# Router, ranking and first gather, taken token tile by token tile, in a two-layer decoder trunk

## The chip, the cores and the metric

The kernel runs on one core of one Trainium2 chip. The metric is the device time in microseconds (us) of one execution; several executions are taken and their median is quoted. Matrix products run on TensorE (PE in the profile, its weight loads PEld), elementwise work on VectorE (DVE), ScalarE (ACT) and GpSimd (POOL), and transfers are issued by SyncE (SP) and others.

## The reference

A sequence of 256 tokens with 1024 channels, float32, passes two layers. Layer 0 is a recurrent block (RG-LRU) and a dense SwiGLU; layer 1 is a causal Conformer convolution module and a mixture of experts with 8 experts, of which each token uses two. Every mixer is preceded by an RMSNorm and added to the residual. What this case is about is the end of the convolution module and the start of the mixture:

```python
def conformer_conv_module(h, ...):
    ...
    u = jax.nn.silu(layer_norm(u, ln_g, ln_b))
    return jnp.einsum("bsn,nd->bsd", u, w_pw2) + b_pw2

def moe_swiglu(h, router, w_gate_up, w_down):
    logits = (hf @ router).astype(jnp.float32)
    vals, idx = lax.top_k(logits, TOP_K)
    weights = jax.nn.softmax(vals, axis=-1)
    gates = jnp.sum(jax.nn.one_hot(idx, N_EXPERTS) * weights[..., None], axis=1)
    for e in range(N_EXPERTS):
        y = y + gates[:, e:e + 1] * swiglu(hf, w_gate_up[e], w_down[e])
```

Here `hf` is the RMSNorm of the residual, with a gain per channel. SwiGLU is `(silu(h @ gate) * (h @ up)) @ down` with 3584 hidden channels.

## The kernel before

**Precision.** Large products are made in three passes. Each float32 operand is split in a rounded part ("hi", format fp32r) and a remainder ("lo"): hi x lo, lo x hi, hi x hi (`passes`, L1383; its three matmuls are L1386 to L1388). ScalarE makes the hi part of the weights (`split_hi`, L429, instruction L435), VectorE the lo part (`split_lo`, L810, instruction L814).

**Weight units.** All weights come as units of 1 MB (128 x 2048), numbered through the whole program: six slots `raw` for what DMA brings, three slots `w_hi` and `w_lo` for split units. A unit takes 12 products of 512 columns on TensorE (24 where both token tiles need it). SyncE loads unit n once unit n-6 has its remainder (`lo_ready`, L269). ScalarE rounds unit n once TensorE has used up unit n-3 (`units_used`, L434). VectorE makes remainders in the order of its own program. "Unit 1" of the change is the second unit of the experts, U_MOE + 1.

**Order.** Each engine has one instruction stream, written out by hand in its own block (`block.tensor`, `block.vector` and so on); an engine runs its stream strictly in order and waits on semaphores. No planner orders anything.

**The stretch around the change, as it was.** (1) `token_major` (L1593) makes the last product of the convolution module, four units, result in banks 0 to 3: 96 products; of the last two units first the left half of the channels for both tiles, then the right half. (2) VectorE adds it to the residual `res` (`add_residual`, L1089) with `split_lo(U_MOE + 1)` between the halves. (3) ScalarE squares the residual for the mean (L440), VectorE adds up (`mean_square`, L820), GpSimd takes the power -1/2 (`rstd`, L342). Behind that same GpSimd instruction all constants of the ranking are made (L366 to L381). (4) TensorE transposes `res` (L1397), ScalarE copies that to `routed_t` (L620), TensorE makes the logits with the router stationary and 256 tokens moving (L1600), ScalarE copies them out (L624), TensorE turns them (L1605), and VectorE multiplies by `rstd`, ranks the 8 logits of each token by comparing each with each (L1106 to L1123). (5) TensorE counts, with a triangular matrix, the chosen tokens ahead of each token (L1610 to L1614), VectorE makes of that the slot in the expert's list and the 0/1 matrix `pick` (L1131 to L1154). (6) VectorE makes the normalised tokens `normed_f` (L1096), ScalarE and VectorE split them in `xs_hi` and `xs_lo`, and `gather_first` (L1654) collects the tokens of expert 0 with 32 matmuls; ScalarE (L637) and VectorE (L1165) split the result in `xe_hi`, `xe_lo`. (7) The first expert products follow. 21 spare matmuls that compute nothing (`keep_clock`, L1440, instruction L1444) stand in the waits of (4) and (5).

**Behind it.** `step(e, j)` (TensorE L1679) makes block j of expert e: gate (two units), the turn of the last block's hidden rows (L1490), up (two units), down of the last block (two units). In `step(0, 1)` TensorE also looks up the tokens of expert 1 (`find_source`, L1665), for which VectorE must have made their `pick` (L1154), and VectorE then writes the row numbers (`source`); GpSimd fetches those rows from `xn_rows`, which it has stored from `normed_f` (L387). ScalarE's Exp for the softmax is L628, its Silu L644; VectorE's `hidden` is L1172, and `find_rows` L1197 to L1208.

Of the kernel before, what the change touches and what calls it, by code (L numbers as in the profile page):

```python
# [28 lines left out]
P = 128  # L29
# [50 lines left out]
def build(nc, A, out):  # L80
    ctx = ExitStack()
    with ctx:
# [36 lines left out]
        with ExitStack() as s:  # L119
# [6 lines left out]
            logit_rows = sb("logit_rows", [NE, SEQ], F32, s)  # L126
# [6 lines left out]
            with ExitStack() as s2:  # L133
                routed_t = sb("routed_t", [P, 4, NC], F32, s2)
            ye_hi = sb("ye_hi", [P, D], F32R, s)
            ye_lo = sb("ye_lo", [P, D], F32R, s)
            zeros = sb("zeros", [P, NC], F32R, s)
            iota = sb("iota", [P, 2 * P], F32, s)
# [4 lines left out]
            cmp_gt = sb("cmp_gt", [P, TT, NE, NE], F32, s)  # L143
            cmp_eq = sb("cmp_eq", [P, TT, NE, NE], F32, s)
# [61 lines left out]
        router_landed, router_ready, logit_rows_r = sem("router_landed"), sem("router_ready"), sem("logit_rows_r")  # L206
# [22 lines left out]
        xg, ye = normed_f[:, 0, :], normed_f[:, 1, :]  # L229
        yr = [t[:, :, :].rearrange("p k n -> p (k n)").bitcast(F32) for t in (xt_hi, xt_lo)]  # L230
# [101 lines left out]
        def _(pool):  # L332
# [21 lines left out]
            def roots_by_tile(first):  # L354
                for t in range(TT):
# [9 lines left out]
            root_of_var(2)  # L365
            nc.gpsimd.memset(zeros[:].bitcast(F32), 0.0).then_inc(consts, 1)  # L366
            nc.gpsimd.memset(ones[:], 1.0).then_inc(pool_step, 1)
            nc.gpsimd.memset(earlier[:], 1.0).then_inc(pool_step, 1)
            nc.gpsimd.iota(iota[:], [[1, 2 * P]], base=0, channel_multiplier=0,
# [8 lines left out]
            nc.gpsimd.iota(tokens[:], [[P, TT], [0, 2]], base=0, channel_multiplier=1,  # L378
                           allow_small_or_imprecise_dtypes=True).then_inc(consts, 1)
            nc.gpsimd.iota(base_row[:], [[0, TT], [P, NE]], base=-WIDE * P, channel_multiplier=0,  # L380
                           allow_small_or_imprecise_dtypes=True).then_inc(consts, 1)  # L381
            pool.wait_ge(consts, 7)
# [34 lines left out]
        def _(act):  # L417
# [194 lines left out]
            split_hi(U_MOE), split_hi(U_MOE + 1)  # L612
            act.wait_ge(res_ready, 3)
            half_squares(0, normed_f)
            for b in range(4):
                if b == 2:
                    act.wait_ge(res_ready, 4)
                    half_squares(1, normed_f)
                act.wait_ge(xr_t, b + 1)
                nc.scalar.activation(routed_t[:, b, :], ps[:, 4 + b, :], ACT.Copy).then_inc(xr_out, 1)  # L620
            act.wait_ge(xs_ready, 1)
            nc.scalar.activation(xs_hi[:, 0, :], normed_f[:, 0, :], ACT.Copy).then_inc(xs_hi_r, 1)
            act.wait_ge(logits_t, 1)
            nc.scalar.activation(logit_rows[:, :], ps[0:NE, 0, 0:SEQ], ACT.Copy).then_inc(logit_rows_r, 1)  # L624
            act.wait_ge(xs_ready, 2)
            nc.scalar.activation(xs_hi[:, 1, :], normed_f[:, 1, :], ACT.Copy).then_inc(xs_hi_r, 1)
            act.wait_ge(lmax_r, 1)
            nc.scalar.activation(gate[:, :, :], gate[:, :, :], ACT.Exp).then_inc(exp_l, 1)  # L628

            def wide_pass(first):  # L630

                def tokens_in(n):
                    if not isinstance(n, int) or n > 0:
                        act.wait_ge(units_used, RAW * (NB * n - 1) + first + 2)
# [41 lines left out]
                tokens_in(0)  # L676
                split_hi(first + 3), split_hi(first + 4)
# [36 lines left out]
            def crowd_pass(first):  # L714
# [4 lines left out]
                def tokens_in(n):  # L719

                    if not isinstance(n, int) or n > 0:
                        act.wait_ge(units_used, RAW * (NB * n - 1) + first + 2)
                    for h in range(2):
                        act.wait_ge(c_gathered, 2 * n + h + 1)
                        nc.scalar.activation(xe_hi[:, 4 * h:4 * h + 4, :].rearrange("p k n -> p (k n)"),
                                             ps[:, 6 + h, :], ACT.Copy).then_inc(c_xe_hi_r, 1)
# [74 lines left out]
        def _(dve):  # L801
# [287 lines left out]
            add_residual(U_MOE, 0, between=U_MOE + 1)  # L1089


            mean_square(3)
            dve.wait_ge(rstd_ready, 3)
            dve.wait_ge(grow_landed, 16)
            for t in range(TT):
                nc.vector.scalar_tensor_tensor(out=normed_f[:, t, :], in0=res[:, t, :], scalar=rstd[:, t:t + 1],  # L1096
                                               in1=grow[:, :], op0=ALU.mult, op1=ALU.mult).then_inc(xs_ready, 1)
            def rest_tokens(t):
                dve.wait_ge(xs_hi_r, t + 1)
                nc.vector.tensor_tensor(xs_lo[:, t, :], normed_f[:, t, :], xs_hi[:, t, :].bitcast(F32), ALU.subtract).then_inc(xs_lo_r, 1)  # L1100

            rest_tokens(0)
            dve.wait_ge(consts, 10)
            dve.wait_ge(logits_t, 2)
            for t in range(TT):
                ins = nc.vector.tensor_scalar(logit[:, t, :], ps[:, 1, t * NE:(t + 1) * NE], rstd[:, t:t + 1], None, ALU.mult)  # L1106
            link(ins)

            for t in range(TT):
                other = logit[:, t:t + 1, :].broadcast_to([P, NE, NE])  # L1110
                own = logit[:, t, :].unsqueeze(2).broadcast_to([P, NE, NE])
                nc.vector.tensor_tensor(cmp_gt[:, t, :, :], other, own, ALU.is_gt)
                ins = nc.vector.tensor_tensor(cmp_eq[:, t, :, :], other, own, ALU.is_equal)
            link(ins)
            for t in range(TT):
                ins = nc.vector.tensor_tensor(cmp_eq[:, t, :, :], cmp_eq[:, t, :, :], earlier[:, :, :], ALU.mult)
            link(ins)
            link(nc.vector.tensor_tensor(cmp_gt[:, :, :, :].rearrange("p t a b -> p (t a b)"),
                                         cmp_gt[:, :, :, :].rearrange("p t a b -> p (t a b)"),
                                         cmp_eq[:, :, :, :].rearrange("p t a b -> p (t a b)"), ALU.add))  # L1120
            link(nc.vector.tensor_reduce(rank[:, :, :].rearrange("p t e -> p (t e)"),
                                         cmp_gt[:, :, :, :].rearrange("p t a b -> p (t a) b"), AX.X, ALU.add))
            nc.vector.tensor_scalar(chosen[:, :, :], rank[:, :, :], 1.5, None, ALU.is_lt).then_inc(ranked, 1)  # L1123
            link(nc.vector.tensor_reduce(small[:, 0:TT], logit[:, :, :], AX.X, ALU.max))
            nc.vector.tensor_tensor(gate[:, :, :], logit[:, :, :], small[:, 0:TT].unsqueeze(2).broadcast_to([P, TT, NE]),
                                    ALU.subtract).then_inc(lmax_r, 1)
            rest_tokens(1)

            link(nc.vector.memset(slot[:, :, NE:NE + 1], -1.0))
# [756 lines left out]
```

## Time and profile before

| | us |
|---|---|
| median of 3 runs | 1506.87 (1506.35 to 1510.42) |
| profiled execution, its own time | 1507.2 |
| its span, first to last instruction | 1505.2 |
| mean granted TensorE clock, share of full | 0.995 |

The span is what the trace covers; the 2.0 us around it are start and end of the execution. Views by stretch and by order of time give places as us from the start of the span. "Idle before <- releaser" says how long an engine stood idle before a row, and what ended that. A TensorE row's duration is longer than the distance to the next row, as matmuls are pipelined.

### The profile page before, as it was taken

Reading aid. Unit: us, or ns where it says so; the run is one execution under the profiler, and the core shown is the slowest. Engines: PE = TensorE matmul, PEld = TensorE weight load, DVE = VectorE, ACT = ScalarE, POOL = GpSimd, SP = SyncE. Lnnn points to the kernel's source line nnn. Section 1 sums busy time; section 2 is a strip of 40 time slices with the busy share of each in tenths; the row PEclk is TensorE's granted clock in tenths of the full one; section 3 lists DMA queues with packets and bytes.
Section 4 is the critical chain, followed back from the end, with each engine's and each line's share of the span. In section 5 each row is a group of like instructions: output and inputs, shape, how many; then the busy total and the mean of one; then the engine's idle time right before and its main releaser. Section 6 shows DMA issues by size and latency. Waiting matters only on the chain.

```text
span 1505.2 us, 19404 instructions
## 1 busy us (share of the span) xinstructions
PE 1469.0 (98%) x6949; PEld 1209.2 (80%) x6949; DVE 1166.4 (77%) x947; ACT 984.7 (65%) x844; POOL 46.3 (3%) x48
## 2 busy tenths in 40 slices
PE   8989999998999999999999999999999999999996
PEld 7968888887987778888888888888888888888874
DVE  6775444445796688888888888888888888888896
ACT  5764433435495667777777777777777777777773
POOL 0100000000000100000000000000000000001100
PEclk9999999999999999999999999999999999999998
DMA  9544555554311489999999999999999999999993
GB/s 314 187 149 169 195 172 190 183 179 154 124 73 43 169 313 377 354 374 384 364 364 387 373 349 388 370 356 386 369 360 375 382 359 371 387 371 349 392 387 113
DMA packets 219383, 438.57 MB, mean 291 GB/s; under 512 B 7966, under 2 KB 10014, under 8 KB 219344
## 3 DMA queue, kind: packets, MB, share of 16 engines
q1 hardware_dynamic: 214912, 425.75, 79.2%
q0 software_dynamic: 2896, 10.49, 1.7%
q10 hardware_dynamic: 1536, 1.80, 0.4%
q8 instruction: 25, 0.41, 0.1%
q14 instruction: 14, 0.11, 0.0%
HBM read 432.24 MB, written 5.77 MB: 291 GB/s over the span
## 4 chain that ended last, share of the span: by engine, by line
PE 93%; DVE 3%; ACT 3%; issue 1%; DMA 0%; POOL 0%; DVEq 0%; SPq 0%; ACTq 0%; POOLq 0%
PE ps L1386 29%; PE ps L1388 28%; PE ps L1387 28%; PE ps L1581 3%; PE ps L1490 2%; DVE w_lo L814 1%; ACT w_hi L435 1%; PE ps L1674 0%; DMA res<-in_x 0%; PE ps L1444 0%; DVE xt_lo L836 0%; DVE rg L915 0%; PE ps L1590 0%; PE ps L1654 0%; PE ps L1585 0%
## 5 line engine op out<-in xcount | busy, mean ns | idle before, releaser
L814 DVE TENSOR_TENSOR w_lo<-raw,w_hi 128x2048 fp32r<-128x2048 f32 x404 | 922.2, 2294 | 252.0 <-ACT w_hi L435 251.8
L435 ACT ACTIVATE w_hi<-raw 128x2048 fp32r<-128x2048 f32 x404 | 774.0, 1919 | 342.4 <-PE ps L1388 337.9
L1386 PE MATMUL ps<-w_lo,xe_hi 128*128 128x512 f32 x896 | 360.4, 402 | 1.6 <-DVE w_lo L814 1.5
L1387 PE MATMUL ps<-w_hi,xe_lo 128*128 128x512 f32 x896 | 354.1, 395 | 0.0
L1388 PE MATMUL ps<-w_hi,xe_hi 128*128 128x512 f32 x896 | 354.0, 395 | 0.0
L1386 PE MATMUL ps<-w_lo,ht_hi 128*128 128x512 f32 x560 | 221.2, 395 | 2.6 <-DVE ht_lo L1176 1.4
L1388 PE MATMUL ps<-w_hi,ht_hi 128*128 128x512 f32 x560 | 221.4, 395 | 0.0
L1387 PE MATMUL ps<-w_hi,ht_lo 128*128 128x512 f32 x560 | 221.1, 395 | 0.0
L1386 PEld LDWEIGHTS ps<-w_lo,xe_hi 128*128 128x128 f32 x896 | 169.3, 189 | 42.3 <-DVE w_lo L814 5.5
L1388 PEld LDWEIGHTS ps<-w_hi,xe_hi 128*128 128x128 f32 x896 | 169.1, 189 | 39.6
L1387 PEld LDWEIGHTS ps<-w_hi,xe_lo 128*128 128x128 f32 x896 | 169.2, 189 | 36.7
L1386 PEld LDWEIGHTS ps<-w_lo,ht_hi 128*128 128x128 f32 x560 | 105.4, 188 | 28.2 <-DVE ht_lo L1176 1.7
L1388 PEld LDWEIGHTS ps<-w_hi,ht_hi 128*128 128x128 f32 x560 | 105.4, 188 | 24.8
L1387 PEld LDWEIGHTS ps<-w_hi,ht_lo 128*128 128x128 f32 x560 | 105.4, 188 | 24.6
L1386 PE MATMUL ps<-w_lo,xt_hi 128*128 128x512 f32 x224 | 89.0, 397 | 0.9 <-DVE xt_lo L836 0.9
L1388 PE MATMUL ps<-w_hi,xt_hi 128*128 128x512 f32 x224 | 88.4, 395 | 0.0
L1387 PE MATMUL ps<-w_hi,xt_lo 128*128 128x512 f32 x224 | 88.4, 394 | 0.0
L1386 PE MATMUL ps<-xt_lo,w_hi 128*128 128x256 f32 x256 | 73.0, 285 | 3.1 <-DVE xt_lo L836 3.1
L1388 PE MATMUL ps<-xt_hi,w_hi 128*128 128x256 f32 x256 | 72.9, 285 | 0.0
L1387 PE MATMUL ps<-xt_hi,w_lo 128*128 128x256 f32 x256 | 72.8, 284 | 0.0
L644 ACT ACTIVATE sil<-ps 128x512 f32<-128x512 f32 x56 | 33.5, 598 | 47.8 <-PE ps L1388 47.8
L1386 PEld LDWEIGHTS ps<-xt_lo,w_hi 128*128 128x128 f32 x256 | 49.0, 191 | 3.7 <-DVE xt_lo L836 2.3
(232 smaller groups left out, 1185.2 us busy)
## 6 DMA issues: line engine op xcount, KB each, us to landing
raw<-in_moe_w_gate_up SPq DMA_DIRECT2D x224, 1024.0 KB, 7.7
raw<-in_moe_w_down SPq DMA_DIRECT2D x112, 1024.0 KB, 7.5
raw<-in_ffn_w_gate_up SPq DMA_DIRECT2D x28, 1024.0 KB, 5.1
raw<-in_ffn_w_down SPq DMA_DIRECT2D x14, 1024.0 KB, 5.0
raw<-in_cnv_w_pw SPq DMA_DIRECT2D x12, 1024.0 KB, 5.0
raw<-in_rec_w_in SPq DMA_DIRECT2D x8, 1024.0 KB, 11.8
raw<-in_rec_w_out SPq DMA_DIRECT2D x4, 1024.0 KB, 5.4
y_rows<-normed_f POOLq DMA_DIRECT2D x7, 512.0 KB, 7.2
```

What stands on the lines that cost most here:

```text
L435: nc.scalar.activation(w_hi[:, part, :], raw[:, slot_n, :], ACT.Copy).then_inc(hi_ready, 1)
L644: nc.scalar.activation(sil[:, 0, :], ps[:, 0, :], ACT.Silu).then_inc(m_sil, 1)
L814: nc.vector.tensor_tensor(w_lo[:, part, :], raw[:, slot_n, :], w_hi[:, part, :].bitcast(F32), ALU.subtract).then_inc(lo_ready, 1)
L1386: nc.tensor.matmul(dst, sh, ml, start=start, stop=False, skip_group_check=loose)
L1387: nc.tensor.matmul(dst, sl, mh, start=False, stop=False, skip_group_check=loose)
L1388: return nc.tensor.matmul(dst, sh, mh, start=False, stop=stop, skip_group_check=loose)
L1490: ins = nc.tensor.transpose(dst[:, q * P:(q + 1) * P], src[:, q * P:(q + 1) * P], ident[:])
L1581: nc.tensor.matmul(ps[:, k % 4, 0:SEQ], diag[:, n % 4, :], upad[:, k, i:i + SEQ], start=(i == 0), stop=(i == PE_TAPS[k // 4] - 1)).then_in ...
```

## The change

The products of the convolution module's last two units are reordered: tile 0 left, tile 0 right, tile 1 left; the last 12 products (tile 1 right) are set aside in two groups of 6 and put between the router steps. Everything of (2) to (6) is done for tile 0, then for tile 1. The router has the tokens stationary and its 8 columns moving, so that the logits lie with tokens on partitions at once: the copy and the turn of the logits are gone. The ranking uses logits without the factor `rstd` (it doesn't change an order); Exp gets it as its scale. `xs_hi` and `xs_lo` are made straight from `res` and `rstd`, without the gain, which is multiplied in after the gather. `normed_f`, with the gain, is made later, behind the first `hidden`. GpSimd's constants are made ahead of the root. The gather goes by quarters (tile, half of the channels) and its result is split per 128 channels. 21 spare matmuls become 6. `split_lo(U_MOE + 1)` moves from between the residual's halves to just ahead of the remainders of the gathered tokens. Exp moves behind the rounding of the fourth expert unit. Steady loops are unchanged but for semaphore counts; the pass for experts with over 128 tokens, which does not run in this data, is adapted.

```diff
@@ GpSimd @@
-            root_of_var(2)
...
+            for t in range(TT):
+                pool.wait_ge(tile_var, t + 1)
+                nc.gpsimd.tensor_tensor(rstd[:, t:t + 1], var[:, t:t + 1], mhalf[:, t:t + 1], ALU.pow).then_inc(tile_rstd, 1)
@@ ScalarE @@
-            split_hi(U_MOE), split_hi(U_MOE + 1)
...
-            nc.scalar.activation(gate[:, :, :], gate[:, :, :], ACT.Exp).then_inc(exp_l, 1)
+            def tokens_hi(t):
+                act.wait_ge(tile_rstd, t + 1)
+                for c in range(2):
+                    s = slice(c * NC, (c + 1) * NC)
+                    nc.scalar.activation(xs_hi[:, t, s], res[:, t, s], ACT.Copy, scale=rstd[:, t:t + 1]).then_inc(xs_hi_r, 1)
+            split_hi(U_MOE)
+            routed_square(0, 0), routed_square(0, 1)
+            routed_evac(0), routed_evac(1)
+            tokens_hi(0)
+            routed_square(1, 0)
+            split_hi(U_MOE + 1)
+            routed_evac(2)
+            routed_square(1, 1)
+            tokens_hi(1)
...
                 split_hi(first + 2)
-                tokens_in(0)
-                split_hi(first + 3), split_hi(first + 4)
+                for k in range(KT):
+                    act.wait_ge(gathered, k // 4 + 1)
+                    nc.scalar.activation(xe_hi[:, k, :], ps[:, 4 + k // 2, (k % 2) * P:(k % 2 + 1) * P], ACT.Copy,
+                                         scale=colv[:, k, V_FFN + 1:V_FFN + 2]).then_inc(xe0_hi_r, 1)
+                split_hi(first + 3)
+                act.wait_ge(lmax_r, TT)
+                for t in range(TT):
+                    nc.scalar.activation(gate[:, t, :], gate[:, t, :], ACT.Exp, scale=rstd[:, t:t + 1]).then_inc(exp_l, 1)
+                split_hi(first + 4)
                 silu(0, first + 2)
@@ VectorE @@
-            add_residual(U_MOE, 0, between=U_MOE + 1)
...
+            def rank_tile(t):
+                dve.wait_ge(logits_t, t + 1)
+                link(nc.vector.tensor_copy(logit[:, t, :], ps[:, t, 0:NE]))
+                other = logit[:, t:t + 1, :].broadcast_to([P, NE, NE])
+                own = logit[:, t, :].unsqueeze(2).broadcast_to([P, NE, NE])
+                nc.vector.tensor_tensor(beaten[:, t, :, 0:NE], other, own, ALU.is_gt)
+                link(nc.vector.tensor_tensor(beaten[:, t, :, NE:2 * NE], other, own, ALU.is_equal))
+                link(nc.vector.tensor_tensor(beaten[:, t, :, NE:2 * NE], beaten[:, t, :, NE:2 * NE], earlier[:, :, :], ALU.mult))
+                link(nc.vector.tensor_reduce(rank[:, t, :], beaten[:, t, :, :], AX.X, ALU.add))
+                nc.vector.tensor_scalar(chosen[:, t, :], rank[:, t, :], 1.5, None, ALU.is_lt).then_inc(ranked, 1)
...
+            add_piece(0, 0), add_piece(0, 1)
+            tile_square(0)
+            add_piece(1, 0)
+            dve.wait_ge(consts, 11)
+            rest_tokens(0, 0), rest_tokens(0, 1)
+            rank_tile(0)
+            add_piece(1, 1)
+            dve.wait_ge(ranked, 1)
+            first_pick(0)
+            dve.wait_ge(xr_t, 4)
+            nc.vector.tensor_copy(routed_t[3], ps[:, 7, :]).then_inc(xr_late, 1)
+            tile_square(1)
+            link(nc.vector.memset(slot[:, :, NE:NE + 1], -1.0))
+            rank_tile(1)
+            rest_tokens(1, 0)
+            dve.wait_ge(ranked, 2)
+            first_pick(1)
+            rest_tokens(1, 1)
+            keep_logits(0), keep_logits(1)
...
-                make_pick(0, None)
...
+                split_lo(first + 1)
+                for k in range(KT):
+                    first_rest(k)
+                split_lo(first + 2), split_lo(first + 3)
                 nc.vector.tensor_copy(token_ids[:, :, :], tokens[:, :, :]).then_inc(pick_r, 1)
                 softmax()
-                split_lo(first + 2)
-                tokens_in(0)
-                for k in range(3, 6):
+                for k in range(4, 6):
                     split_lo(first + k)
                 hidden(0, first + 4)
+                dve.wait_ge(grow_landed, 16)
+                for t in range(TT):
+                    nc.vector.scalar_tensor_tensor(out=normed_f[:, t, :], in0=res[:, t, :], scalar=rstd[:, t:t + 1],
+                                                   in1=grow[:, :], op0=ALU.mult, op1=ALU.mult).then_inc(xs_ready, 1)
                 step(0, 1, skip=2, pick_of=1, pick_used=(gathered, 2), fetch=1)
@@ TensorE @@
+            def route(t):
+                for k in range(KT):
+                    if t == 1 and k >= 4:
+                        pe.wait_ge(xr_late, 1)
+                    else:
+                        pe.wait_ge(xr_out, 2 * t + k // 4 + 1)
+                    if k in (2, 5):
+                        keep_clock(1, 7 - 3 * t)
+                    ins = nc.tensor.matmul(ps[:, t, 0:NE], routed_t[2 * t + k // 4][:, (k % 4) * P:(k % 4 + 1) * P], router[:, k, :],
+                                           start=(k == 0), stop=(k == KT - 1))
+                ins.then_inc(logits_t, 1)
...
+            turn_routed(0, 0), turn_routed(0, 1)
+            for k in range(2):
+                z_product(1, 1, 1, k)
+            route(0)
+            for k in range(2, 4):
+                ins = z_product(1, 1, 1, k)
+            ins.then_inc(units_used, 1)
+            turn_routed(1, 0)
+            pe.wait_ge(consts, 11)
+            keep_clock(2, 7)
             pe.wait_ge(ranked, 1)
...
+            nc.tensor.matmul(ps[:, 0, 2 * NE:3 * NE], upper[:], chosen[:, 0, :], start=True, stop=True).then_inc(counted, 1)
+            turn_routed(1, 1)
+            route(1)
...
+            pe.wait_ge(pick_r, 1)
+            pe.wait_ge(xs_lo_r, 2)
+            gather_first(0, 0)
+            pe.wait_ge(ranked, 2)
...
+            gather_first(0, 1)
+            pe.wait_ge(pick_r, 2)
+            for h in range(2):
+                pe.wait_ge(xs_lo_r, 2 + h + 1)
+                gather_first(1, h).then_inc(gathered, 1)
```

## Rows read from the trace of the kernel before

**Rows 1.** The page, part 1: busy time, share and instructions of each engine.
```profile
PE 1469.0 (98%) x6949; PEld 1209.2 (80%) x6949; DVE 1166.4 (77%) x947; ACT 984.7 (65%) x844; POOL 46.3 (3%) x48
```

**Rows 2.** By stretch: length, busy PE, PEld, DVE, ACT, POOL; clock, DMA share, GB/s.
```profile
494.55:511.28 16.73, 15.76 (x99) 11.81 (x97) 13.44 (x35) 9.46 (x15) 5.11 (x11) 1.00 0.35 127
511.28:528.09 16.81, 16.81 (x74) 13.49 (x74) 10.52 (x7) 11.90 (x8) 0.00 (x0) 1.00 0.63 209
528.09:530.59 2.50, 0.60 (x6) 0.36 (x4) 2.50 (x4) 2.30 (x3) 0.00 (x0) 1.00 1.03 371
530.59:535.00 4.41, 4.41 (x13) 3.56 (x14) 2.84 (x2) 0.58 (x1) 0.00 (x0) 0.61 1.04 392
...
543.78:545.31 1.53, 0.00 (x1) 0.00 (x0) 1.53 (x2) 1.49 (x1) 0.00 (x0) 1.00 1.06 424
```

**Rows 3.** Order of time, PE: start, duration, line, operation [idle before <- releaser].
```profile
494.55 1.03 PE L1397 MATMUL ps<-ident,res 128*128 128x128 f32 x8
...
497.11 3.62 PE L1600 MATMUL ps<-routed_t,router 128*8 128x256 f32 x16
501.19 0.28 PE L1605 MATMUL ps<-ident,logit_rows 8*128 8x8 f32 x2 [0.46 <-ACT logit_rows L624]
...
504.44 0.39 PE L1610 MATMUL ps<-chosen,upper 128*128 128x8 f32 x2
...
505.58 2.34 PE L1444 MATMUL ps<-xt_hi 128*128 128x512 f32 x9
507.76 0.22 PE L1654 MATMUL ps<-pick,xs_hi 128*128 128x128 f32 x1
...
511.28 0.45 PE L1386 MATMUL ps<-w_lo,xe_hi 128*128 128x512 f32 x1
...
530.59 0.38 PE L1665 MATMUL ps<-token_ids,pick 128*128 128x2 f32 x2 [1.90 <-DVE pick L1154]
```

**Rows 4.** Order of time, DVE, from the mean square to the picks of expert 1.
```profile
497.52 0.16 DVE L820 SCALAR_TENSOR_TENSOR var<-ss 128x2 f32<-128x2 f32 x1 [1.49 <-ACT normed_f L440]
498.49 2.48 DVE L1096 SCALAR_TENSOR_TENSOR normed_f<-res,rstd,grow 128x1024 f32<-128x1024 f32 x2 [0.81 <-POOL rstd L342]
...
503.89 0.29 DVE L1121 TENSOR_REDUCE rank<-cmp_gt 128x16 f32<-128x128 f32 x1
504.21 0.17 DVE L1123 TENSOR_SCALAR chosen<-rank 128x16 f32<-128x16 f32 x1
...
522.85 2.29 DVE L814 TENSOR_TENSOR w_lo<-raw,w_hi 128x2048 fp32r<-128x2048 f32 x1 [1.42 <-ACT w_hi L435]
525.06 0.68 DVE L1172 TENSOR_TENSOR hid<-sil,ps 128x512 f32<-128x512 f32 x1
525.65 4.48 DVE L814 TENSOR_TENSOR w_lo<-raw,w_hi 128x2048 fp32r<-128x2048 f32 x2
530.06 0.47 DVE L1154 TENSOR_SCALAR pick<-iota,slot 128x128 fp32r<-128x128 f32 x2
```

**Rows 5.** Order of time, ACT, from the rounding of the fourth expert unit on.
```profile
514.38 1.91 ACT L435 ACTIVATE w_hi<-raw 128x2048 fp32r<-128x2048 f32 x1 [2.31 <-PE ps L1388]
517.18 1.92 ACT L435 ACTIVATE w_hi<-raw 128x2048 fp32r<-128x2048 f32 x1 [0.88 <-PE ps L1388]
519.12 1.28 ACT L644 ACT_TABLE_LOAD   x1
520.41 0.60 ACT L644 ACTIVATE sil<-ps 128x512 f32<-128x512 f32 x1
```

**Rows 6.** Order of time, POOL: the root, and the fetch of expert 1's tokens.
```profile
497.76 0.70 POOL L342 TENSOR_TENSOR rstd<-var,mhalf 128x2 f32<-128x2 f32 x1 [141.58 <-DVE var L820]
...
541.27 1.07 POOL L397 DMA_INDIRECT normed_f<-xn_rows,source  x1 [38.40 <-DVE source L1160]
```

**Rows 7.** Order of time: eight roundings and remainders of 256 columns, earlier in the program.
```profile
357.05 3.03 ACT L457 ACTIVATE xt_hi<-ps,colv 128x256 fp32r<-128x256 f32 x8 [2.13 <-PE ps L1560]
357.92 3.23 DVE L836 SCALAR_TENSOR_TENSOR xt_lo<-ps,colv,xt_hi 128x256 fp32r<-128x256 f32 x8 [1.07 <-ACT xt_hi L457]
```

More of the change, by code:

```diff
@@ L229, in build @@
         xg, ye = normed_f[:, 0, :], normed_f[:, 1, :]
+        routed_t = [half[:, c, :] for half in (sil, hid) for c in range(2)]
         yr = [t[:, :, :].rearrange("p k n -> p (k n)").bitcast(F32) for t in (xt_hi, xt_lo)]
@@ L1102, in _, with add_piece @@
[L1102 to L1109, printed above, removed]
+            def add_piece(t, c):
+                if t == 0:
+                    dve.wait_ge(pw_done, c + 1)
+                else:
+                    dve.wait_ge(units_used, U_PW2 + 3 + c)
+                s = slice(c * NC, (c + 1) * NC)
+                nc.vector.tensor_tensor(res[:, t, s], res[:, t, s], ps[:, 2 * t + c, :], ALU.add).then_inc(res_piece, 1)
@@ L1115, in _ @@
[L1115 to L1127, printed above, removed]
-            link(nc.vector.memset(slot[:, :, NE:NE + 1], -1.0))
-            dve.wait_ge(counted, 1)
@@ L1592, in _ @@
             keep_clock(16, 7)
-            token_major(U_PW2, (z_hi, z_lo), 0, cz_lo, by_tile=True)
-            turn_tokens(res, res_ready, 2, range(4, 8), xr_t)
-            pe.wait_ge(router_ready, 1)
-            for k in range(KT):
-                pe.wait_ge(xr_out, k // 2 + 1)
-                ins = nc.tensor.matmul(ps[0:NE, 0, 0:SEQ], router[:, k, :], routed_t[:, k // 2, (k % 2) * SEQ:(k % 2 + 1) * SEQ],
-                                       start=(k == 0), stop=(k == KT - 1))
-            ins.then_inc(logits_t, 1)
@@ new lines, in _ @@
+            for c in range(2):
+                pe.wait_ge(lo_ready, U_PW2 + c + 1)
+                for t in range(TT):
+                    for k in range(4):
+                        if c == 0 and t == 0:
+                            pe.wait_ge(cz_lo, k + 1)
+                        ins = z_product(t, c, 0, k)
+                ins.then_inc(units_used, 1)
+            for c in range(2):
+                pe.wait_ge(lo_ready, U_PW2 + 2 + c + 1)
+                for k in range(4):
+                    if c == 0:
+                        pe.wait_ge(cz_lo, 4 + k + 1)
+                    ins = z_product(0, c, 1, k)
+                ins.then_inc(pw_done, 1)
@@ new lines, in _, with gather_first @@
+            turn_routed(1, 1)
+            route(1)
+            def gather_first(t, h):
+                for k in range(4 * h, 4 * h + 4):
+                    dst = ps[:, 4 + k // 2, (k % 2) * P:(k % 2 + 1) * P]
+                    for part, x in enumerate((xs_hi, xs_lo)):
+                        ins = nc.tensor.matmul(dst, x[:, t, k * P:(k + 1) * P], pick[:, t, :],
+                                               start=(t == 0 and part == 0 and k % 2 == 0), stop=(t == TT - 1 and part == 1),
+                                               skip_group_check=True)
+                return ins
@@ L1645, in down @@
                         ins.then_inc(units_used, 1)
-                def gather_first():
-                    pe.wait_ge(pick_r, 1)
-                    for k in range(KT):
-                        dst = ps[:, 6 + k // 4, (k % 4) * P:(k % 4 + 1) * P]
-                        for t in range(TT):
-                            for part, x in enumerate((xs_hi, xs_lo)):
-                                ins = nc.tensor.matmul(dst, x[:, t, k * P:(k + 1) * P], pick[:, t, :],
-                                                       start=(t == 0 and part == 0), stop=(t == TT - 1 and part == 1))
-                        if k % 4 == 3:
-                            ins.then_inc(gathered, 1)
                 def find_source(n):
-                    pe.wait_ge(pick_r, n + 2)
+                    pe.wait_ge(pick_r, n + 3)
                     if not isinstance(n, int) or n > 1:
@@ L1689, in step @@
                     down(s - 1, first + 2, s, fresh=fresh)
-                gather_first()
-                gate_or_up(0, first, tokens=1)
+                gate_or_up(0, first, first_tokens=True)
                 gate_or_up(1, first + 2)
```

172 lines of the change are left out of this document (91 added, 81 removed).

## The prediction, made before the changed kernel was seen

> **What bounds the kernel now.** I read the page first: TensorE is busy 98% of the span [rows 1], so time comes out only where TensorE waits, runs at the lower clock, or does work that computes nothing. Then the table by stretch [rows 2], cut at the last product of the convolution module, the first product of the experts, the token lookup of expert 1 (L1665) and the next wait. It shows what the change works on: 16.73 us between the last convolution product and the first expert product, in which TensorE is "busy" for 15.76 us, a good part of that on 21 spare matmuls (9 of them in 2.34 us [rows 3]). Third, the same table behind the change: of the 2.50 us from 528.09 to 530.59 TensorE works 0.60, and the 4.41 us after it run at 0.61 of the clock. So 20 us behind the place that is edited VectorE is already late. The order of time of the engines [rows 3 to 6] says by how much, and with what.
>
> **Part 1: tail of the convolution, router, ranking, gather.** I lay the new order on the clock of the old trace, which is the same up to 485 us. A product takes (528.09-511.28)/72 = 0.233 us (six units of 12 products [rows 2]). The 96 products stay 96; the last 12 (tile 1, right half) are set aside, so the other 84 end 12 x 0.233 = 2.8 us before 494.55, at 491.75. Tile 0's two pieces of the residual are there by then: their products end at 486.2 and 489.0. TensorE then has, without a hole if the others keep up:
> 8 transposes, 0.9 (8 took 1.03 with their tail [rows 3]) -> 492.65; 6 products, 1.4 -> 494.05; router of tile 0.
> The router in its new form (tokens stationary, 8 columns moving, fp32) is not in the trace. Nearest are the count matmuls, the same form, at (505.58-504.44)/5 = 0.228 us; at the other end the old router, 3.62/8 = 0.45 us for 256 columns [rows 3]. I take 0.228, since the form is the same: 8 x 0.228 + 2 spare x 0.25 = 2.3 -> 496.4; 6 products -> 497.8; 4 transposes, 2 spare, 1 count, 4 transposes, 1.6 -> 499.4; router of tile 1, 2.3 -> 501.7; first quarter of the gather, 8 x 0.111 (32 took the 3.52 us from 507.76 to 511.28 [rows 3]) -> 502.6.
> Ranking of one tile on VectorE is six small linked operations, up to 0.32 each (503.89 to 504.21 [rows 4]), which I add up to 1.35; tile 0's (496.5 to 497.9) is hidden behind the 6 products. Tile 1's is not: logits at 501.9, ranked 503.3, so TensorE waits 0.7. Counts, 4 x 0.228 -> 504.2; three quarters of the gather, 2.7 -> 506.9.
> Tile 1's 1/rms comes late because it is queued behind the copy of routed_t[3]: copy 499.6 to 500.2, root on GpSimd 0.97 later (497.52 to 498.49 for the same hop [rows 4, 6]), 501.1; ScalarE's two rounded halves, about 0.55 each, 502.2. That still beats the gather, which wants them from 505.1. If it did not, each 0.1 would go straight into the start.
> VectorE after the ranking: rest of half a tile 0.6, slot and pick 0.6, other half 0.6, maxima 0.6 -> 505.6. Here stands the moved weight remainder of unit 1: 2.2 us, until 507.8, with the gathered tokens ready on ScalarE since 506.5. Then the first of eight small remainders. In the trace a remainder of 256 columns takes (3.23-0.48)/7 = 0.39 and a rounding 0.365 [rows 7]; a 128-column one lies below that and above the 0.2 of a linked small operation, I take 0.26 and 0.35 with its tail. First expert product: **508.2** instead of 511.28, a gain of **3.1**, 1.2 us of which TensorE idles. The other seven remainders come every 0.26 us against 0.70 for three products, so they are hidden. Ends: 507.2 if nothing but the gather held it, 510.5 with the old router price.
>
> **Part 2: what moved behind the first product.** Let S be the first expert product. ScalarE's rounding of the fourth expert unit waits for the first unit's products: S+3.1 in both (514.38 [rows 5]). Before, the next rounding then waited for TensorE until 517.18, an idle 0.88 [rows 5]. Now table load and Exp stand there: 1.28 + 0.22 + 0.1 for the second Exp, less the idle 0.88, plus small change = 0.6. Rounding, Silu's table (1.28), Silu and the next rounding follow without a hole [rows 5], so the sixth unit's remainder starts at S+12.2, before S+11.6 (522.85 [rows 4]): **+0.6**. TensorE meets that as a wait of 0.45 and then as part of the next one.
> Then VectorE does hid, and, new in this place, the two full tiles of normed_f: 2.48 with tail, **+2.4** without (498.49 [rows 4]). Behind them in its queue: two weight remainders (4.41), the picks of expert 1, and only then may TensorE look up (L1665). This chain ended last before, as [rows 3, 4] show: hid 525.06, remainders 525.65, picks 530.06, L1665 530.59, with TensorE idle 1.90. Nothing between can slide, every link touches the next. The lookup is at S + 19.31 + 0.6 + 2.4 = S + 22.3 = 530.5, before 530.59. TensorE idles 4.4 us there instead of 1.9.
> **Sum: -3.1 + 0.6 + 2.4 = -0.1 us.** What follows L1665 hangs on TensorE's own progress as before, the 1.53 at 543.78 too.
>
> **Edits at nothing.** GpSimd's constants move ahead of the root; it had idled 141.58 us [rows 6]. The store of normed_f for the fetch goes out some 24 us later, at about 526; the fetch that needs it starts at 541.27 [rows 6] and the store may take longer than that gap only if it trebles. The load that waits for unit 1's remainder goes out at 507.8 instead of 493.4; ScalarE may round that unit only once five units of products are used up, at S+14, so it has 14 us for 1 MB; were that cover gone, each us would be one of TensorE's. Softmax waits for Exp at S+6.6, before the remainder it now stands behind ends. Sizes and loops of all later steps are unchanged.
>
> **A rule weighed.** The table load's row is 1.28 us, and Silu starts 0.01 us after it [rows 5]. The Trainium skill (ScalarE: Activation LUTs, What ACT_TABLE_LOAD costs) puts a drain of about 1.38 us on top of a load. By the row the moved Exp costs 0.6 as above; by the page it would cost 2.0 and the result would be 1.4 slower, 1508.3. The rows speak against it, and the Silu load has the same form before and after.
>
> **Rivals.** (a) The chain of part 2 binds less than I say, as the two normed_f tiles would be hidden: the gain of 3.1, less 0.6, stays, and a shorter wait may spare the slow stretch too ((1-0.61) x 4.41 = 1.7 us [rows 2]): 1502.3 to 1504.5. Against it: the 1.90 idle already ends on this chain.
> (b) The clock. It fell behind one idle stretch of 1.90 us, and stayed at 1.00 through gaps of 0.46 in the transition and 1.53 at 543.78 [rows 2, 3]. The change takes 15 of 21 spare matmuls away, puts 8-column work there, and makes holes of 0.7, 1.2 and 4.4 us. A stretch at the lower level (1.2 in place of 2.4 GHz) in the transition, or a second one behind the lookup, costs what the existing one does, 1.7 us: 1508.7, with both 1510.4. The Trainium skill (TensorE: Matmul & The Clock Gate, A second HAM failure mode: psum-queue depth-cycling) says that frequent short idles between groups of matmuls make the clock oscillate; the 0.46 gap's 1.00 does not bear that out, larger holes are not shown. (c) The slower side: the lower clock sets in at the 8-column router of tile 1 (from 499.4) and holds through counts, gather and the first expert units; each stretch costs 1.7 and moves S, and with S the lookup; three of them give 1512. It decides once three stretches fall low; no stretch of before was low between 494.55 and 528.09 [rows 2]. (d) The drain of the page's rule, 1508.3.
>
> **How the numbers follow.** The profiled execution took 1507.2 (its span of 1505.2 and 2.0 around it), the median of the runs is 1506.87. -0.1 gives 1507.1 and 1506.8; I say **1507.0**. Chances: forecast (1505.5 to 1508.5) 0.55, (a) 0.12, (b) 0.22, (c) 0.08, (d) 0.03. The range 1503.8 to 1510.4 takes in the ends of S and two slow stretches. A measurement of this kernel tells about 0.3%, 4.5 us, from no change: faster than that needs the best end of (a), 0.04; slower is (c), 0.08; the same 0.88.
>
> **What would show it.** Right: first expert product 3 us earlier, ScalarE's table load between the two roundings behind it, normed_f between hid and the remainders on VectorE, and a wait of L1665 on the pick of 4 to 5 us, ending within 1 us of 530.6. Wrong: a first product later than 509.5 (router price or late 1/rms), a wait at the lookup of under 3 us (rival a), a granted clock under 1.00 between 495 and 525 (b, c).

## The result, and the profile after

| | median | runs | against before |
|---|---|---|---|
| before, run beside it | 1508.38 us | 9 | |
| changed kernel | 1511.32 us | 9 | ratio 1.0023, 95% interval 1.0013 to 1.0033 |

The change makes the kernel slower by 2.9 us in the medians. The forecast was 1507.0, with 1503.8 to 1510.4 as its range. The kernel before itself came out at 1508.38 in nine runs (1506.87 in the three shown above), so the forecast "-0.1 against before" missed by 3.0, and the range's upper end by 0.9.

The profiled execution took 1513.51. The table by stretch of the changed kernel, cut at the first transposes, the counts of tile 1, the first expert product, the end of its slow part, the turn of the hidden rows, the lookup of expert 1 (the counterpart of [rows 2]); columns are length, busy PE, PEld, DVE, ACT, POOL, clock, DMA share, GB/s:

```profile
493.50:504.75 11.25, 10.69 (x78) 9.71 (x76) 6.41 (x22) 8.12 (x13) 1.81 (x3) 1.00 0.06 23
504.75:511.25 6.50, 6.50 (x33) 6.50 (x33) 5.31 (x13) 2.08 (x5) 0.00 (x0) 0.53 0.07 12
511.25:515.19 3.94, 3.94 (x10) 3.07 (x11) 3.36 (x7) 1.14 (x4) 0.00 (x0) 0.50 0.69 250
515.19:530.77 15.58, 15.06 (x65) 11.82 (x63) 11.07 (x15) 12.90 (x10) 0.00 (x0) 0.99 0.69 229
530.77:535.67 4.90, 0.60 (x5) 0.36 (x3) 4.90 (x6) 2.88 (x3) 0.77 (x1) 1.00 0.98 363
535.67:540.00 4.33, 4.33 (x13) 3.54 (x14) 2.74 (x2) 0.00 (x0) 0.00 (x0) 0.61 1.00 336
```

What matters here is the clock column: 0.53 and 0.50 over some 10 us, where in the kernel before every stretch from 494.55 to 528.09 was at 1.00 [rows 2]. The order of time on TensorE shows what that does (the counterpart of [rows 3]):

```profile
503.91 0.27 PE L1707 MATMUL ps<-pick,xs_lo 128*128 128x128 f32 x1
504.75 0.39 PE L1716 MATMUL ps<-chosen,ones 128*128 128x8 f32 x2 [0.56 <-DVE chosen L1137]
...
506.55 0.41 PE L1707 MATMUL ps<-pick,xs_hi 128*128 128x128 f32 x1
506.76 0.41 PE L1707 MATMUL ps<-pick,xs_lo 128*128 128x128 f32 x1
...
511.25 0.73 PE L1433 MATMUL ps<-w_lo,xe_hi 128*128 128x512 f32 x1
511.78 0.63 PE L1434 MATMUL ps<-w_hi,xe_lo 128*128 128x512 f32 x1
512.21 0.63 PE L1435 MATMUL ps<-w_hi,xe_hi 128*128 128x512 f32 x1
...
535.67 0.38 PE L1762 MATMUL ps<-token_ids,pick 128*128 128x2 f32 x2 [4.31 <-DVE pick L1189]
```

The gather's matmuls stand 0.21 apart instead of 0.11, and the first expert products 0.43 instead of 0.233. VectorE and ScalarE behind the first product (the counterparts of [rows 4] and [rows 5]):

```profile
525.54 2.29 DVE L832 TENSOR_TENSOR w_lo<-raw,w_hi 128x2048 fp32r<-128x2048 f32 x1 [1.42 <-ACT w_hi L438]
527.75 0.68 DVE L1207 TENSOR_TENSOR hid<-sil,ps 128x512 f32<-128x512 f32 x1
528.35 2.47 DVE L1272 SCALAR_TENSOR_TENSOR normed_f<-res,rstd,grow 128x1024 f32<-128x1024 f32 x2
530.74 4.49 DVE L832 TENSOR_TENSOR w_lo<-raw,w_hi 128x2048 fp32r<-128x2048 f32 x2
535.14 0.48 DVE L1189 TENSOR_SCALAR pick<-iota,slot 128x128 fp32r<-128x128 f32 x2
```

```profile
516.27 1.92 ACT L438 ACTIVATE w_hi<-raw 128x2048 fp32r<-128x2048 f32 x1 [3.64 <-PE ps L1435]
518.20 1.28 ACT L694 ACT_TABLE_LOAD   x1
519.50 0.49 ACT L694 ACTIVATE gate<-gate,rstd 128x8 f32<-128x8 f32 x2
519.90 1.90 ACT L438 ACTIVATE w_hi<-raw 128x2048 fp32r<-128x2048 f32 x1
521.81 1.28 ACT L655 ACT_TABLE_LOAD   x1
523.11 0.60 ACT L655 ACTIVATE sil<-ps 128x512 f32<-128x512 f32 x1
```

**Setting two traces side by side.** Upstream of the edit this execution already runs 1.75 late, most of it from a part early in the program that the change does not touch: from 17.1 to 20.5 the clock is at 0.50 here and at 1.00 in before. I take the 1.75 off by an instruction that both have, the bias on the residual, first in before and then here:

```profile
482.17 2.35 DVE L1086 TENSOR_TENSOR res<-res,bias_row 128x1024 f32<-128x1024 f32 x2
```

```profile
483.92 2.35 DVE L1104 TENSOR_TENSOR res<-res,bias_row 128x1024 f32<-128x1024 f32 x2
```

"Set back" below means: less the lead of that row over 482.17. Set back, the first expert product is at 509.5 (before 511.28: -1.8), the lookup at 533.9 (before 530.59: +3.3). Link by link, the +3.3 is made up of: -1.8 for the first product, +1.9 for ten products at the lower clock (ScalarE's next rounding 5.02 us after the first product, 516.27 - 511.25, against 3.10 in before), +0.8 for Exp and its load (from the rounding of the fourth expert unit at 516.27 to that of the sixth at 523.60 it is 7.33, in before from 514.38 to 520.91 it is 6.53), +2.4 for normed_f (hid to lookup 7.92, before 5.53). Behind the lookup the two traces run alike, this one 3.3 to 3.8 late, up to about 1400; a wait of 0.7 for a weight remainder at 1437 belongs to another 1.2 that before does not lose there.

### The profile page after: what moved, and what is told of

Same layout as the page of the kernel before. It is cut to its first block, busy times and chain, and to the rows that moved or that the text cites. A ratio compares the mean times of both kernels' runs of the same rounds, so it can differ in the third digit from the quotient of the medians.

```text
span 1511.4 us, 19424 instructions
## 1 busy us (share of the span) xinstructions
PE 1470.3 (97%) x6948; PEld 1212.1 (80%) x6948; DVE 1169.0 (77%) x959; ACT 985.1 (65%) x851; POOL 45.6 (3%) x49
## 4 chain that ended last, share of the span: by engine, by line
PE 90%; DVE 4%; ACT 3%; DMA 2%; issue 1%; POOL 0%; DVEq 0%; SPq 0%; ACTq 0%; POOLq 0%
PE ps L1433 28%; PE ps L1435 27%; PE ps L1434 27%; PE ps L1628 3%; PE ps L1537 2%; DMA raw<-in_moe_w_down 2%; DVE w_lo L832 1%; ACT w_hi L438 1%; PE ps L1774 0%; DMA res<-in_x 0%; PE ps L1707 0%; DVE xt_lo L854 0%; DVE rg L933 0%; PE ps L1637 0%; PE ps L1632 0%
```

## The experiments

Two theories stood against each other. **C**: the low clock in the transition is what turned an even change into a loss. **Q**: VectorE's queue ahead of the lookup sets the time alone, whatever happens before it. Table of all runs; "first" and "lookup" are the first expert product and the lookup of expert 1 in the one profiled execution, set back; "low us" is the mean over all executions of 2 x (1 - granted clock) x span, roughly the us at the lower level (it holds the ten or so us at the end, where TensorE has no work):

| run | median | ratio to before (95%) | first | lookup | low us |
|---|---|---|---|---|---|
| before | 1508.4 to 1509.3 | 1 | 511.3 | 530.6 | 15.6 to 17.1 |
| changed | 1511.32 | 1.0023 (1.0013, 1.0033) | 509.5 | 533.9 | 27.5 |
| e1_spares | 1510.40 | 1.0019 (1.0010, 1.0029) | 509.1 | 531.6 | 20.4 |
| e2_gain_late | 1507.96 | 0.9999 (0.9990, 1.0008) | 508.8 | 530.0 | 23.8 |
| e3_both | 1507.47 | 0.9996 (0.9987, 1.0006) | 509.1 | 529.2 | 17.8 |
| e4_before_6_spares | 1512.25 | 1.0030 (1.0017, 1.0042) | 515.0 | 535.5 | 27.6 |
| e5_spares_holes | 1511.94, one run | | 510.7 | 533.3 | |
| e6_spares_router | 1510.95, one run | | 509.1 | 533.6 | |
| e7_pick_early | 1505.17 | 0.9979 (0.9970, 0.9988) | 509.1 | 527.1 | 16.5 |
| e8_best | 1502.69 | 0.9966 (0.9954, 0.9979) | 509.1 | 526.3 | 15.0 |
| e9_before_queue | 1503.16 | 0.9964 (0.9952, 0.9976) | 511.3 | 528.4 | 13.5 |
| e10_rest_first | 1507.22 | 0.9993 (0.9983, 1.0004) | 508.5 | 528.6 | 18.1 |
| e11_exp_early | 1506.43 | 0.9989 (0.9980, 0.9998) | 509.1 | 528.4 | 16.7 |
| e12_no_extra_spares | 1504.41 | 0.9976 (0.9966, 0.9985) | 508.6 | 527.0 | 24.0 |
| e13_best_again | 1503.30 | 0.9967 (0.9955, 0.9978) | 509.4 | 527.2 | 18.9 |
| e14_before_queue | 1503.92 | 0.9970 (0.9959, 0.9981) | 511.3 | 528.4 | 14.6 |

**e1_spares: hold the clock.**

```diff
-                    if k in (2, 5):
+                    if k in (1, 3, 5, 7):
...
             gather_first(0, 0)
+            keep_clock(2, 3)
...
                 gather_first(1, h).then_inc(gathered, 1)
+            keep_clock(4, 3)
```

> The changed kernel with 10 more spare matmuls: four instead of two among the eight router products of each tile, two behind the first quarter of the gather, four behind its last quarter. Theory C (the clock): the three low stretches from 505 to 515 cost the 3.3 us by which the lookup of expert 1 comes late; with the spares the clock stays at 1.00 up to the lookup, the first expert product comes about 3 us earlier than in before (the two spares of tile 1 in the router cost 0.5, so 2.5), and the time is before -0.5 to +1. Theory Q (VectorE's queue alone): the lookup hangs on VectorE whatever the clock does, so the time stays at before +3.

In its profile the clock holds and the lookup comes 2.3 us earlier than in the changed kernel. By stretch, from the first gather on:

```profile
502.45:509.24 6.79, 6.37 (x50) 5.45 (x48) 6.18 (x17) 4.30 (x10) 0.52 (x1) 1.00 0.01 3
509.24:526.88 17.64, 17.06 (x73) 13.45 (x74) 14.68 (x22) 12.91 (x10) 0.00 (x0) 1.00 0.77 262
526.88:531.77 4.89, 0.60 (x5) 0.36 (x4) 4.89 (x6) 2.88 (x3) 0.77 (x1) 0.87 1.00 368
531.77:540.00 8.23, 8.23 (x26) 6.64 (x27) 3.12 (x3) 1.91 (x1) 0.00 (x0) 0.66 0.97 335
```

Over twelve runs, though, the kernel stays 1.9 us over before in the medians (2.9 by the ratio), where theory C wanted -0.5 to +1. The traces account for this. The lookup itself is 1.0 later than in before (531.6 against 530.6), and in the last two rows the wait of 4.3 us (0.60 of 4.89 busy) is followed by a longer part at the lower clock (8.23 us at 0.66) than the 1.90 of before was (4.41 at 0.61 [rows 2]). Neither theory had the second part. The spares themselves cost something too: the remainder of unit 1, on which the first product hangs, starts 0.9 later than in the changed kernel (set back, 506.4 against 505.5).

**How much clock a wait at the lookup costs** differs from execution to execution. These are 15 us around the lookup, from 5 before to 10 behind it, in the profiles of before, the changed kernel, e1 and e10 (below):

```profile
525.59:540.59 15.00, 13.10 (x53) 10.42 (x52) 10.96 (x12) 8.60 (x6) 0.00 (x0) 0.89 0.82 293
530.67:545.67 15.00, 10.69 (x43) 8.50 (x42) 10.86 (x12) 6.72 (x5) 0.77 (x1) 0.89 0.92 326
526.77:541.77 15.00, 10.71 (x39) 8.48 (x38) 9.89 (x8) 6.16 (x5) 0.77 (x1) 0.77 0.92 326
526.84:541.84 15.00, 13.09 (x60) 10.52 (x59) 12.21 (x21) 9.61 (x7) 0.00 (x0) 1.00 0.95 331
```

The changed kernel and e1 wait equally long there (4.31 and 4.29), yet the clock over the 15 us is 0.89 in one and 0.77 in the other. Over all profiles, a wait of 4.3 goes with 0.89 twice (changed, e6) and with 0.77 twice (e1, e5); a wait of 1.9 goes with 0.89 three times (before, e2, e3) and with 1.00 three times (e4, e10, e11); without a wait it is 1.00 all six times (e7, e8, e9, e12, e13, e14). So a longer wait tends to cost more clock, but one profile does not fix the amount.

**e2_gain_late: the two tiles of normed_f out of the queue.**

```diff
-                for t in range(TT):
-                    nc.vector.scalar_tensor_tensor(out=normed_f[:, t, :], ...
                 step(0, 1, skip=2, pick_of=1, pick_used=(gathered, 2), fetch=1)
                 find_rows()
-                with dve.Fori(2, NB) as j:
+                step(0, 2)
+                gained(0)
+                step(0, 3)
+                gained(1)
+                with dve.Fori(4, NB) as j:
                     step(0, j)
```

> The changed kernel with the two full tiles of normed_f taken out of VectorE's queue ahead of the lookup and put one each behind the hidden rows of blocks 2 and 3 of expert 0. Theory C: clock as in the changed kernel (low for some 10 us), lookup 2.4 us earlier, so before +0.5 to +1. Theory Q: the two tiles are the cause, so the same +0.5 to +1, but then run e1 shows no gain. Rival (normed_f is hidden): before +3, no change.

The lookup waits 1.91 instead of 4.31, and the time falls by 3.4 us in the medians to that of before:

```profile
532.96 0.38 PE L1766 MATMUL ps<-token_ids,pick 128*128 128x2 f32 x2 [1.91 <-DVE pick L1189]
```

2.4 of them are the tiles; the rest was not taken apart by a run. This is a larger part than e1 gave. In its profile the clock is low in the transition here too, though for 6.8 us instead of 10.2.

**e3_both** is e1 and e2 together.

> Both edits, the spares and the later normed_f. Theory C with my sums: -3.1 for the earlier first product, +0.5 for spares in the router, +0.6 for the moved Exp, nothing for normed_f: before -2. Theory Q: as e2, before +0.5 to +1. If the clock still falls in spite of the spares: before +0.5 to +1 too, with the low stretches in the profile.

-1 us in the medians, but the interval includes no change at all. In its profile the lookup is 1.4 us earlier than before, as the sum would have it without normed_f (-2.2 for the first product, +0.8 for Exp). Against e2 the spares bring 0.5 us, less than the intervals can tell from nothing.

**e4_before_6_spares: fewer spares alone, in the old order.**

```diff
-            keep_clock(12, 3)
+            keep_clock(3, 3)
...
-            keep_clock(9, 3)
+            keep_clock(3, 3)
```

> The kernel before with 6 instead of 21 spare matmuls (3 and 3). TensorE then waits idle where spares were: about 2.3 us for the ranking and 1.5 us for the picks. Theory C: the clock falls at one to three stretches from about 505 on and the time rises by 1.5 to 4 us. Rival (the old order did not need its spares, the 8-column router form is what counts): the clock stays at 1.00, before +-0.5.

+4.5 us by the ratio (interval +2.6 to +6.3), +3.8 in the medians. The order of time shows the hole, and the stretch behind it the clock:

```profile
506.01 0.60 PE L1610 MATMUL ps<-chosen,upper 128*128 128x8 f32 x2 [2.06 <-DVE chosen L1123]
```

```profile
506.01:516.55 10.54, 10.54 (x45) 9.85 (x46) 6.23 (x18) 2.61 (x3) 0.00 (x0) 0.50 0.37 124
```

So taking 15 of the 21 spare matmuls away costs some 4 us where they stood. They looked like 3 to 4 us to be saved.

**e5_spares_holes and e6_spares_router** split the ten spares of e1: the six in the holes, and the two per tile in the router.

> The changed kernel with spare matmuls in its holes only: two behind the first quarter of the gather (where TensorE waited 0.56 us for the ranking of tile 1) and four behind the last quarter. The router keeps its two per tile. If the holes bring the clock down: granted clock 1.00 from 495 up to the lookup. If it is the 8-column router work of tile 1 that counts too little: the clock is low from about 505 as in the changed kernel.

> The counterpart: four instead of two spare matmuls among the eight router products of each tile, nothing in the holes. If the 8-column work is what brings the clock down: 1.00 at least up to the end of the gather, and the first expert product some 1.5 us earlier than in the changed kernel. If the holes do: low from about 505 as there.

Low in both. The two stretches 505 to 510 and 510 to 515, e5 first, then e6:

```profile
505.00:510.00 5.00, 5.00 (x29) 5.00 (x29) 4.45 (x10) 1.54 (x5) 0.00 (x0) 0.59 0.02 3
510.00:515.00 5.00, 5.00 (x19) 4.15 (x19) 4.21 (x9) 1.39 (x5) 0.00 (x0) 0.73 0.62 210
```

```profile
505.00:510.00 5.00, 4.46 (x27) 4.21 (x27) 4.93 (x13) 2.29 (x8) 0.00 (x0) 0.67 0.02 5
510.00:515.00 5.00, 5.00 (x16) 3.87 (x16) 2.98 (x5) 0.73 (x1) 0.00 (x0) 0.64 0.78 216
```

In e5 TensorE is busy for all of 505 to 510 and the clock is at 0.59; so it fell without a hole, behind products with 8 and 128 moving columns. In e6 the first product came as early as in e1 and yet ran slowly. Each half leaves the clock low in the one execution seen; only both together held it, and that not always (e13).

**e7_pick_early: expert 1's 0/1 matrix ahead of the two remainders**, on top of e3_both.

```diff
+                    if skip and pick_of is not None:
+                        make_pick(pick_of, pick_used)
+                        pick_of = None
                     for k in range(skip, 4):
                         split_lo(first - 2 + k, s)
```

> Both edits of e3_both (spares, later normed_f), and the 0/1 matrix of expert 1 made ahead of the two weight remainders instead of behind them. If VectorE's queue ahead of the lookup is what holds TensorE: the wait of 1.89 us at the lookup goes, and the low stretch behind it with it (1.7), so e3_both -3 to -3.6, or before -4. Rival (the wait only moves to the weight remainder behind the lookup): the remainder ends within 0.3 us of when it is wanted, so under 0.5 us gained.

-3.3 us against before by the medians (1505.17, and 1508.46 beside it), -2.6 against e3_both by the ratios. The lookup follows the turn without a wait:

```profile
529.02 0.36 PE L1771 MATMUL ps<-token_ids,pick 128*128 128x2 f32 x2
```

**e8_best** adds Exp in ScalarE's idle time and the row numbers in two parts behind blocks 4 and 5.

```diff
-                find_rows()
...
+                step(0, 4)
+                find_rows(0)
+                step(0, 5)
+                find_rows(1)
+                step(0, 6)
```

> As e7_pick_early, and Exp moved to ScalarE's idle time ahead of the gathered tokens (0.6 in my sum), and the row numbers (find_rows) cut in two and made behind blocks 4 and 5 of expert 0 rather than in front of block 2's weights, where TensorE waited 1.4 to 1.5 us. Expected: before -5.5 to -6.5. If the slack of VectorE in later blocks (about 2.4 us per block) is not there when it is wanted, half of the last 1.5 comes back as waits for the weights.

-5.8 us, the best version up to here. The wait for the weights at block 2 is gone, and up to 620 us no wait of TensorE over 0.4 takes its place.

**e9_before_queue: the same two queue edits in the kernel before**, its transition untouched.

> The kernel before, order of router and gather untouched, all 21 spare matmuls, with only the two edits of VectorE's queue behind the transition: the 0/1 matrix of expert 1 ahead of the two weight remainders, and the row numbers in two parts behind blocks 4 and 5. If the waits of 1.90 and 1.53 us are due to that queue: both go, with the low stretch behind the first, so before -4.5 to -5. Then what is left for the reordered transition itself, e8_best against this run, is 1 us or less. If the queue's edits only pay with the reordered transition: before -1 or less.

-5.6 us, as much as e8_best within the intervals. VectorE's order of time, with the pick now behind hid (in before it stood behind the remainders [rows 4]):

```profile
526.79 0.68 DVE L1172 TENSOR_TENSOR hid<-sil,ps 128x512 f32<-128x512 f32 x1
527.39 0.48 DVE L1154 TENSOR_SCALAR pick<-iota,slot 128x128 fp32r<-128x128 f32 x2
527.78 4.49 DVE L814 TENSOR_TENSOR w_lo<-raw,w_hi 128x2048 fp32r<-128x2048 f32 x2
```

**e10_rest_first: unit 1's remainder behind the gathered tokens'**, on top of e3_both.

```diff
-                split_lo(first + 1)
                 for k in range(KT):
                     first_rest(k)
+                split_lo(first + 1)
```

> As e3_both, but the remainder of unit 1 behind the eight small remainders of the gathered tokens instead of ahead of them. My reading of the trace: the gathered tokens are rounded from about 508 on, the eight remainders would then end at 510.4 and unit 1's at 512.7, while TensorE wants unit 1 2.8 us after its first product. So the first product comes 0.5 us earlier or as before, and TensorE waits 1 to 2 us for unit 1: e3_both +0.5 to +1.5. If the place of that remainder does not matter: e3_both +-0.3.

The expectation missed: TensorE waits 0.45 for unit 1 instead of 1 to 2, the first product and the lookup come 0.6 earlier than in e3_both, and the ratio is no worse (0.9993 against 0.9996). So that part of the change is worth nothing that can be told, either way. In this profile, as in that of e11, the clock stays at 1.00 behind a wait of 1.9 at the lookup (last row of the four above). In e3_both it fell there.

**e11_exp_early: Exp ahead of the gathered tokens**, on top of e3_both.

> As e3_both, with Exp (and its table load) put into ScalarE's idle time ahead of the gathered tokens instead of between two weight roundings. If the moved Exp costs the 0.6 us of my sum: the lookup of expert 1 comes 0.6 us earlier after the first expert product than in e3_both, and the wait of 0.56 us for the sixth unit's remainder goes: e3_both -0.6. If the load brought a drain of 1.4 us with it: -2.0. If Exp is hidden anyway: 0.

The lookup comes 0.8 earlier than in e3_both, the ratio goes from 0.9996 to 0.9989. No drain appears: between Exp's table load and the instruction behind it there is, as in [rows 5], next to nothing where nothing else is waited for (518.20 + 1.28, then 519.50 above). The Trainium skill's further 1.38 us (ScalarE: Activation LUTs, What ACT_TABLE_LOAD costs) is not there in this kernel.

**e12 to e14, on one chip.** e12_no_extra_spares is e8_best without the ten spares of e1; e13 and e14 are e8 and e9 once more, side by side.

> e8_best without its ten extra spares: the changed transition as it was handed over, with VectorE's queue and Exp mended behind it. The lookup no longer hangs on VectorE's queue, so nothing absorbs a late first product. Theory C: low stretches from about 505 on as in the changed kernel; the first product and the ten products at the lower level cost 2 to 3 us: e8_best +2 to +3, and slower than e13_before_queue. If the clock only cost because it was paired with the queue: e8_best +-0.5.

> The same kernel as e8_best, on one chip with the next one. By its trace the lookup came 2.2 us earlier than in e9_before_queue on the same clock of the program, yet the medians of their runs differed by 0.5 on two chips. If the reordered transition with a held clock is worth what its trace shows: 2 us under e14_before_queue. If the clock takes it back on the average of runs: equal within 1.

> The same kernel as e9_before_queue, beside e13_best_again: before -5.4, and 2 us over e13_best_again if the traces of the two tell the whole difference.

The expectation of e12 calls e14 "e13_before_queue". e12 is 1.1 us over e13, less than the expected 2 to 3, and their intervals overlap. e13 and e14 are 0.6 apart, with intervals that lie on each other. The profile of e13 shows one reason, with all ten spares in place:

```profile
510.00:515.00 5.00, 5.00 (x21) 4.17 (x21) 5.00 (x10) 2.42 (x10) 0.00 (x0) 0.66 0.30 81
```

On the average of its runs e13 has 18.9 us at the lower level, e14 14.6. Taken at the same granted clock, e8_best is faster than e9_before_queue: 1502.7 against 1504.3 at 0.995, 1501.4 against 1502.7 at 0.996 (two runs each, on two chips). On one chip, e13 against e14, it is 1503.1 (one run) against 1504.2 (five) at 0.995, and 1502.9 (three) against 1503.8 (one) at 0.994. So the reordered transition seems to gain 0.8 to 1.6 us of work, on few runs, and gives a good part of it back in clock.

## Why the prediction was wrong, point by point

- **The transition's own steps held up to the clock's fall.** Set back, the gather began at 501.4 (I had 501.7), tile 1 was ranked at 503.0 (503.3). The router of one tile took 2.16 us with its two spares (495.78 to 497.94), where I had 2.3; a product with 8 columns came to 0.19 rather than the 0.228 of the count matmuls.
- **The step that failed is the clock, a term put at nothing.** The sum ran at 1.00 throughout, on the ground that "no stretch of before was low" there. But that was so because of the 21 spares, of which the change drops 15; I had named this as a rival and gave one or two such stretches 0.22, three 0.08. The profile has some 10 us of it in a row, from the counts of tile 1 on. The first product came at 509.5 instead of 508.2, and the ten products behind it cost another 1.9: 3.2 us, and the forecast missed by 3.0. The 1.3 ahead is the clock's: VectorE had unit 1's remainder done on time (set back 507.7, forecast 507.8), and then stood idle 0.94 for the gathered tokens, whose matmuls ran at the lower clock (row below, as it stands in the trace). In e4 fewer spares alone bring the clock down too, in the old order; with more spares, e1 held it at 1.00 in its profile.

```profile
510.44 1.13 DVE L1256 SCALAR_TENSOR_TENSOR xe_lo<-ps,colv,xe_hi 128x128 fp32r<-128x128 f32 x4 [0.94 <-ACT xe_hi L689]
```

- **The queue behind it was right in kind and size.** normed_f +2.4 (measured 2.39), a wait at the lookup of 4.31 (forecast 4.4). Exp +0.6 was mis-sized: it measured 0.8, and the prediction's own terms (1.28 + 0.22 + 0.1 - 0.88) add up to 0.72. Rival (a), that normed_f is hidden, is refuted by e2.
- **Rival (c) came closest, and was off in place and price.** It had the clock fall at the router of tile 1 (from 499.4) and cost 5 us. It fell behind that router, at the counts (set back, 503.5), and cost 1.3 ahead of the first product and 1.9 behind it: much of the low part lay on the gather, which TensorE would partly have spent waiting for unit 1's remainder anyway.
- **What the longer wait costs in clock** was named and not put in the sum. In the profile of the changed kernel it cost no more than in before (4.33 us at 0.61 against 4.41 at 0.61 [rows 2]); in e1's it did (8.23 at 0.66).
- **The range** was laid around a median of three runs, which lay 1.5 under that of nine. Around the nine, its upper end would have held the result, but the forecast itself, no change, would still have missed a loss of 2.9.
- **Rule weighed.** The drain of a table load: not there, in both places of Exp.

What stays open: e1 is only 0.9 us faster than the changed kernel in the medians, though in its profile the lookup is 2.3 earlier. The longer low part behind the wait takes about 1.0 of that back (the next `hid` comes at 541.7 against 543.0, set back), in the one execution seen. Where the clock falls in the runs that were not profiled is not known, so the split of the 2.9 us between clock and queue rests on one profile of each version. Why the clock fell in e5 and e6, with half of the spares each, is open too.

## What to carry to other kernels

Ahead of any plan that shortens a transition, look at what the next wait behind it hangs on: here moving a pick of 0.5 us ahead of two weight remainders, and 2.6 us of bookkeeping to later blocks, gave 5.6 us in the old order. In the new order the same, with Exp moved, took e3_both from -1.0 to -5.8, and the whole rebuilt transition beside it is worth next to nothing (e13 against e14, 0.6). Spare matmuls are a price paid for the clock behind them, so an edit that removes them has to be costed with that clock low as well, and not as work saved alone. And where two forms differ by 2 us in 1500, compare many runs, and group them by granted clock.

## What the runs showed of the hardware

- The spread of one kernel's runs is the clock's. The 30 runs of before beside e1 to e4, grouped by mean granted clock: 1504.4 at 0.997, 1506.0 at 0.996, 1507.4 at 0.995, 1508.9 at 0.994, 1510.4 at 0.993; 1.5 us per 0.001, which is what half speed for twice that time comes to (2 x 0.001 x 1505 = 3 us low, half of them lost). A profile from the fast end compared with one from the slow end would show 6 us with no change at all.
- The clock fell to 0.59 with TensorE busy in every us (e5), behind eight-column fp32 matmuls and 128-column ones, and held at 1.00 through a hole of 1.53 us between 512-column products [rows 2].
- The same idle stretch does not always bring the clock down. A wait of 1.9 us at the lookup was followed by a part at the lower clock in three profiles (before, e2, e3) and by none in three others (e4, e10, e11).
